# Gates ahead of the second pass, all state steps inside its last 50 products with double buffers, attention's early loads over four tiles

## The chip, the cores and the metric

The kernel runs on one core of a Trainium2 chip. The metric is the device time of one execution in microseconds. Engines are named as in the profile: PE (TensorE, matmuls), PEld (its weight loads), DVE (VectorE), ACT (ScalarE), POOL (GpSimd) and SP (SyncE, which here only issues transfers).

## The reference

The input x has 2048 tokens of 1024 channels, in float32. Two blocks follow each other; the change lies in the second, a norm followed by this mixer (cut):

```python
def hybrid_mixer(h, w_in, b_in, conv_w, conv_b, rpb, ml_norm_w, w_out):
    proj = h @ w_in + b_in
    (na_q, na_k, na_v, na_z, ml_q, ml_k, ml_v, ml_o, ml_z,
     i_f, f_f, i_b, f_b) = jnp.split(proj, split_idx, axis=-1)   # 9 x 512 columns, 4 x 4
    na_out = neighbourhood_attention(na_q, na_k, na_v, rpb) * jax.nn.silu(na_z)
    qk = jax.nn.silu(centred_short_conv(jnp.concatenate([ml_q, ml_k], axis=-1), conv_w, conv_b))
    mq, mk = jnp.split(qk, 2, axis=-1)
    ...
    h_fwd = mlstm_chunkwise(mq, mk, mv, i_f, f_f)
    h_bwd = flip(mlstm_chunkwise(flip(mq), flip(mk), flip(mv), flip(i_b), flip(f_b)))
    ...
    return jnp.concatenate([na_out, ml_out], axis=-1) @ w_out

def mlstm_chunkwise(q, k, v, i_pre, f_pre):
    ...
    def step(carry, inp):
        C, n, m = carry
        k_c, v_c, a_c, bl_c = inp
        m_new = jnp.maximum(bl_c + m, jnp.max(a_c, axis=-1))
        decay = jnp.exp(bl_c + m - m_new)
        w = jnp.exp(a_c - m_new[..., None])
        C_new = decay[..., None, None] * C + jnp.einsum('bhs,bhse,bhsd->bhed', w, v_c, k_c)
        ...
```

## The kernel before, in words

The projection `h @ w_in` is class `Proj`. Its work is one list of items, `Proj.work`, which is written out in `__init__` and which every engine's code walks in the same order. There are three kinds of items. A row item (`mv`, `nv` or `mo` with a number m) computes 128 tokens by 512 columns in 24 pieces of work on PE, each of the eight k tiles by three matmuls (high and low parts of both operands, `mm3`, L158 to L160). A `gates` item computes the 16 gate columns for 512 tokens. A product is one of seven matrix products, twelve times `mm3`'s set for four k tiles each, that together make one quad, a quarter-size block product of q, k or z columns; `products(ps)` gives 12 quads, 84 items, for one half of the tokens. The list runs: mv0 to mv7, gates, nv0 to nv7, mo0 to mo7, the 84 products of the first half; then, from item `second` on, mv8 to mv15, gates 2 and 3, nv8 to nv15, from item `c0[1]` on the 84 products of the second half, and from item `mo0` on the rows mo8 to mo15. The second half's products are four quads of mk and nz columns, four of nk and nq, four of mq and mz. The first attention scores are issued inside the last mo row.

In a row item DVE splits weights into high and low parts (`split_low`, L1592) for the items ahead, then adds the bias to the row's sums (L2025, into `pg`), then makes further splits (`op`, `ring`). ACT takes the sigmoid of an mo row (L1904) and POOL stores it (L2143). In a product item POOL, DVE and ACT join the products and run the short convolution.

The mLSTM's gates and chunk states are computed inside this list, as `ticks`: after item n every engine runs the ticks that `ticks[n]` names. `plan_ticks` fills this table. Ticks 0 to 17 are small steps of class `Gates`: scans on DVE, exponentials on ACT, and transposes or broadcasts by PE, of 128x128 tiles or less, that go through one bank. PE's code of a tick may wait for DVE's tick of the same item, and the other way round. Ticks 18 and up are the 31 steps of class `States`, sixteen backward and fifteen forward in time. In the tick of step s, PE first does the product of step s-1 (L2882, four heads, `banks<-swv,skT` or `skC`) and then, for the first sixteen, four transposes of the k tile of step s (L2894). ACT copies the turned k out to `skT` and stores it to `kTD`; later steps load it back. POOL weighs the v tile (L2863, `swv<-sv,wT`), after the product of the step before has ended, since there is one `swv`. DVE adds the product to the decayed state (L2844), and SP stores the state to `CD`. SP loads k (`skC<-mk`) and v (`sv<-mv`) for a step; there is one buffer of each, so the load of k waits for the transposes of the step before, and that of v for its weighing. These loads stand in SP's single queue between the weight loads (`praw<-in_w_in`) of the products.

Two row-item ticks differ: from mo0 on a row has two ticks, one after the fourth k tile, in the middle of the row, and one after the row.

Attention's first loads are `Attention.early_sp`, called by SP with the number i of the mo row: at i = 0 all its q, k tiles (`hd`), at 1 the bias tables (`tab`), at 4 z and v.

Of the kernel before, what the change touches and what calls it, by code (L numbers as in the profile page):

```python
# [1236 lines left out]
class Proj:  # L1237
# [9 lines left out]
    def __init__(self, k, banks, out, gw):  # L1247
# [39 lines left out]
        work += [("mv", m) for m in range(8, NT)] + [("gates", 2), ("gates", 3)] + [("nv", m) for m in range(8, NT)]  # L1287
# [58 lines left out]
    def plan_splits(self):  # L1346
# [35 lines left out]
        put(pre, r + 7, rows(4, 0, 8))  # L1382
# [87 lines left out]
    def plan_ticks(self):  # L1470

        c0 = self.c0[1]
        at = [c0 + 2 * i for i in range(18)] + [c0 + 36 + 2 * i for i in range(11)] + [c0 + 59 + 3 * i for i in range(9)]
        self.ticks = {n: [i] for i, n in enumerate(at)}
        t = len(at)
        for m in range(7):
            self.ticks[self.mo0 + m] = [t + 2 * m, t + 2 * m + 1]
        self.ticks_sp = {}
        order = sorted(self.ticks)
        for a, b in zip(order, order[1:]):  # L1480
            self.ticks_sp.setdefault(a + 1 if a + 1 < b else b, []).extend(self.ticks[b])
        self.ticks_sp.setdefault(order[0], []).extend(self.ticks[order[0]])
# [234 lines left out]
    def sp(self, e, att, states):  # L1717
# [3 lines left out]
        for n, x in enumerate(self.work):  # L1721
# [46 lines left out]
            if n == second + 9:  # L1768
                w.wait_ge(*self.row_step.ge(32))
                self.load_bias(e, 0, "mo")  # L1770
            if n == self.c0[1] + 77:
                self.load_h(e, w, 8)
            if n >= mo0:
                att.early_sp(e, w, n - mo0)
            for t in self.ticks_sp.get(n, ()):
                states.sp(e, w, t)
# [98 lines left out]
    def act(self, e, att, states):  # L1875
# [3 lines left out]
        for n, x in enumerate(self.work):  # L1879
# [5 lines left out]
            if n == 0:  # L1885
                out.last_act(e, w)
            out.tail_turn(e, w, n)
# [104 lines left out]
    def dve(self, e, att, states):  # L1992
# [4 lines left out]
        for n, x in enumerate(self.work):  # L1997
# [7 lines left out]
            if n == 0:  # L2005
                out.last_dve(e, w)
            for ps, q, t in self.tasks(n):
                self.join(e, w, ps, q, t)
# [172 lines left out]
    def pe(self, e, att, states):  # L2181
# [3 lines left out]
        for n, x in enumerate(self.work):  # L2185
# [21 lines left out]
            elif row:  # L2207
# [5 lines left out]
                for y in range(KT):  # L2213
# [28 lines left out]
            for tick in self.ticks.get(n, ())[int(row):]:  # L2242
                states.pe(e, w, tick)
# [12 lines left out]
class Attention:  # L2256
# [340 lines left out]
class Gates:  # L2597
# [6 lines left out]
    def __init__(self, k, ident, const, pG):  # L2604
        self.k, self.ident, self.const, self.pG = k, ident, const, pG
        self.X = {n: k.at(n, 96 + 0.5 * x, [P, P]) for x, n in enumerate(("I", "F", "lf", "b", "u", "M", "nN", "w", "em"))}
        self.ones, self.zero = k.at("gones", 100.5, [P, P]), k.at("gzero", 101, [P, P])
        self.R, self.dg, self.L = k.at("R", 101.5, [1, 4, P]), k.at("dg", 103.5, [P, 2, P]), k.at("L", 104.5, [P, 8])
        self.i_in, self.f_in, self.n_st = k.dsem("i_in"), k.dsem("f_in"), k.dsem("n_st", "pool")
        self.pre, self.v, self.post, self.g_full = k.sem("g_pre"), k.sem("g_step"), k.sem("g_post"), k.sem("g_full")  # L2610

# [123 lines left out]
class States:  # L2735
# [5 lines left out]
    def __init__(self, k, proj, ident):  # L2741
        self.k, self.proj, self.ident = k, proj, ident

        self.kC, self.kT = k.at("skC", 96, [P, 4, P]), k.at("skT", 98, [P, 4, P])
        self.v, self.wv = k.at("sv", 100, [P, 4, P + 1]), k.at("swv", 102.03125, [P, 4, P + 1])
        self.state = [k.at(f"state{i}", 104.0625 + 2.03125 * i, [P, 4, P + 1]) for i in range(2)]
        b = [proj.banks[i] for i in proj.reserved]
        self.pT, self.pU = b[0], b[1:3]
        self.k_in, self.v_in, self.kt_in = k.dsem("sk_in"), k.dsem("sv_in"), k.dsems("skt_in", 2)
        self.kt_st, self.cd_st = k.dsem("kt_st"), [k.dsem("cd_st"), k.follow(proj.out.mixer.c_in, 1)]  # L2750
# [3 lines left out]
        self.g0, self.s0 = 1, 18  # L2754

# [4 lines left out]
    def keys(self, s):  # L2760

        return self.kT if s <= NT or s % 2 == 0 else self.kC

    def done(self, w):

        w.wait_ge(*self.g.v.ge(Gates.DONE))
        w.wait_ge(*self.g.n_st.ge(Gates.STORES))
# [11 lines left out]
    def sp(self, e, w, n):  # L2779
        k, proj = self.k, self.proj  # L2780
        if n == self.g0 - 1:
            w.wait_ge(*proj.full.ge(proj.c0[1]))
# [4 lines left out]
        if 0 <= s < self.STEPS:  # L2787
            c, _, i = self.at(s)
            cs = slice(c * P, (c + 1) * P)
            if s == 0:  # L2790
                self.done(w)
                proj.stored_all(w, "mk")
# [54 lines left out]
    def pool(self, e, w, n):  # L2847
        if n == self.g0 - 1:
            w.wait_ge(*self.proj.full.ge(self.proj.c0[1]))
# [3 lines left out]
        if s == 0:  # L2853
            self.done(w)
            e.memset(self.v[:, :, P:P + 1], 1.0).then_inc(*self.g.const.inc())
            w.wait_ge(*self.g.const.last())
        if 0 <= s < self.STEPS and s != NT - 1:
            c, d, i = self.at(s)
            w.wait_ge(*self.v_in.ge(i + 1))
# [3 lines left out]
            e.tensor_tensor(self.wv[:], self.v[:], wT[:, 4 * d:4 * d + 4, c:c + 1].to_broadcast([P, 4, P + 1]),  # L2863
                            ALU.mult).then_inc(*self.weighed.inc())

    def pe(self, e, w, n):
# [20 lines left out]
        if 0 <= s < NT:  # L2887
            w.wait_ge(*self.k_in.ge(s + 1))
# [4 lines left out]
            for h in range(4):  # L2893
                t = e.transpose(self.pT[:, h * P:(h + 1) * P], self.kC[:, h, :], self.ident[:])  # L2894
# [574 lines left out]
def whole(k):  # L3469

    k.gates_out = [k.at(n, 204.75 + 0.5 * i, [P, 8, NT]) for i, n in enumerate(("wT", "uT", "eT", "mpB", "dcB"))]
    with ExitStack() as ctx:
# [15 lines left out]
        with k.nc.Block() as block:  # L3488
# [33 lines left out]
            k.retire(ended + proj.loads())  # L3522
# [74 lines left out]
```

## Time and profile before

| what | us |
|---|---|
| median of 3 runs (1904.11 to 1905.24) | 1905.05 |
| the profiled execution | 1903.02 |
| its span in the profile | 1901.2 |

| engine | busy us | share of the span |
|---|---|---|
| PE | 1830.1 | 96% |
| DVE | 1165.1 | 61% |
| ACT | 756.8 | 40% |
| POOL | 741.6 | 39% |

The busy shares are averages over stages with different limits. A wait is read from the stage in which it stands: the views below give, for a stretch of time or a group of instructions, how long an engine was busy, how long it stood still before an instruction, and what ended that. The granted clock is the share of TensorE's full 2.4 GHz that it was given.

### The profile page before, as it was taken

How to read it: one execution, taken by the hardware profiler on the slowest of the kernel's cores; microseconds unless marked ns; L12 is line 12 of the kernel's file. 1: busy time of each engine (PE TensorE's matmuls, PEld its weight loads, DVE VectorE, ACT ScalarE, POOL GpSimd, SP SyncE). 2: the span in 40 equal slices, each digit the busy share in tenths (PEclk: the TensorE clock that was granted, in tenths of full speed). 3: DMA queues.
4: the chain of work that ended last, by engine and by line, in shares of the span. 5: the costliest groups of instructions: out<-in, count | busy, mean ns of one | idle time of the engine just before them, and what ended most of it. 6: DMA issues, size and time to landing. Idle time of an engine off the chain costs nothing.

```text
span 1901.2 us, 27025 instructions
## 1 busy us (share of the span) xinstructions
PE 1830.1 (96%) x9747; PEld 1500.1 (79%) x9747; DVE 1165.1 (61%) x2348; ACT 756.8 (40%) x1552; POOL 741.6 (39%) x1037
## 2 busy tenths in 40 slices
PE   9999999999999999999999999999578999999998
PEld 8888888888887788888877877778456777788886
DVE  6556565675666343767653686657423777777765
ACT  7321111133444222544442354334203667655552
POOL 2112223233642243444524455544114777544442
PEclk9999999999999999999999999999778999999999
DMA  6223142367986732333584235776753776867663
GB/s 198 91 78 118 62 133 81 106 207 221 308 308 230 245 92 73 109 118 115 155 270 163 74 107 166 229 223 202 227 186 112 240 229 231 270 217 238 228 227 111
DMA packets 261521, 332.48 MB, mean 175 GB/s; under 512 B 43270, under 2 KB 175270, under 8 KB 261356
## 3 DMA queue, kind: packets, MB, share of 16 engines
q1 hardware_dynamic: 230876, 244.75, 41.7%
q0 software_dynamic: 23600, 77.61, 11.4%
q10 hardware_dynamic: 6912, 8.39, 1.3%
q8 instruction: 78, 1.28, 0.3%
q14 instruction: 55, 0.45, 0.1%
HBM read 223.61 MB, written 107.54 MB: 174 GB/s over the span
## 4 chain that ended last, share of the span: by engine, by line
PE 88%; DMA 3%; DVE 3%; POOL 2%; issue 1%; SPq 1%; ACT 1%; POOLq 0%; DVEq 0%; ACTq 0%
PE banks L158 24%; PE banks L160 24%; PE banks L159 24%; PE banks L2592 3%; PE banks L2555 2%; PE banks L2574 2%; PE banks L3189 1%; PE banks L3191 1%; PE banks L2882 1%; DMA skC<-mk 1%; DMA sv<-mv 1%; PE banks L3159 1%; PE banks L247 1%; PE banks L1122 1%; PE banks L2575 1%
## 5 line engine op out<-in xcount | busy, mean ns | idle before, releaser
L158 PE MATMUL banks<-op,ring 128*128 128x512 f32 x672 | 267.2, 398 | 3.1 <-DVE pg L1938 1.6
L160 PE MATMUL banks<-op,ring 128*128 128x512 f32 x672 | 264.2, 393 | 0.0
L159 PE MATMUL banks<-op,ring 128*128 128x512 f32 x672 | 264.1, 393 | 0.0
L158 PE MATMUL banks<-hT,wu 128*128 128x512 f32 (+1 forms) x528 | 204.6, 387 | 0.9 <-DVE wu L525 0.6
L160 PE MATMUL banks<-hT,wu 128*128 128x512 f32 (+1 forms) x528 | 202.3, 383 | 0.0
L159 PE MATMUL banks<-hT,wu 128*128 128x512 f32 (+1 forms) x528 | 202.2, 383 | 0.0
L158 PEld LDWEIGHTS banks<-op,ring 128*128 128x128 f32 x672 | 127.0, 189 | 31.6 <-DVE pg L1938 2.0
L160 PEld LDWEIGHTS banks<-op,ring 128*128 128x128 f32 x672 | 126.9, 189 | 28.4
L159 PEld LDWEIGHTS banks<-op,ring 128*128 128x128 f32 x672 | 127.1, 189 | 27.0
L1973 DVE SCALAR_TENSOR_TENSOR ca<-cu,cw,ca 128x512 f32<-128x512 f32 (+2 forms) x128 | 113.5, 887 | 35.8 <-ACT ca L1831 34.6
L1592 DVE TENSOR_TENSOR ring<-praw,ring 128x512 fp32r<-128x512 f32 x160 | 130.8, 841 | 5.6 <-ACT ring L1587 5.3
L158 PE MATMUL banks<-ring,op 128*128 128x512 f32 x320 | 126.5, 395 | 1.8 <-DVE ring L1592 1.8
L160 PE MATMUL banks<-ring,op 128*128 128x512 f32 x320 | 126.4, 395 | 0.0
L159 PE MATMUL banks<-ring,op 128*128 128x512 f32 x320 | 126.2, 394 | 0.0
L2025 DVE TENSOR_TENSOR pg<-banks,br 128x512 f32<-128x512 f32 x48 | 33.1, 689 | 150.7 <-PE banks L160 131.6
L158 PEld LDWEIGHTS banks<-hT,wu 128*128 128x128 f32 x528 | 99.2, 188 | 25.4 <-ACT ub L483 4.3
L1587 ACT ACTIVATE ring<-praw 128x512 fp32r<-128x512 f32 x160 | 97.0, 622 | 54.1 <-PE banks L160 48.6
L160 PEld LDWEIGHTS banks<-hT,wu 128*128 128x128 f32 x528 | 99.2, 188 | 19.5
L159 PEld LDWEIGHTS banks<-hT,wu 128*128 128x128 f32 x528 | 99.3, 188 | 18.4
L2416 ACT ACTIVATE p<-s,ast 128x480 f32<-128x480 f32 (+1 forms) x128 | 83.7, 655 | 53.2 <-DVE ast L2456 53.1
L158 PE MATMUL banks<-ws,ys 128*128 128x512 f32 x256 | 100.5, 393 | 0.0
L160 PE MATMUL banks<-ws,ys 128*128 128x512 f32 x256 | 99.8, 390 | 0.0
(315 smaller groups left out, 4268.8 us busy)
## 6 DMA issues: line engine op xcount, KB each, us to landing
opraw<-hT SPq DMA_DIRECT2D x17, 1024.0 KB, 10.1
wa<-in_w_ada SPq DMA_DIRECT2D x48, 256.0 KB
praw<-in_w_in SPq DMA_DIRECT2D x12, 1024.0 KB, 8.8
praw<-in_w_in SPq DMA_DIRECT2D x24, 512.0 KB, 4.0
praw<-in_w_in SPq DMA_DIRECT2D x48, 256.0 KB, 3.8
yT<-sg POOLq DMA_DIRECT2D x32, 256.0 KB, 3.1
oraw<-yT SPq DMA_DIRECT2D x32, 256.0 KB, 5.5
xr<-in_x SPq DMA_DIRECT2D x16, 512.0 KB, 5.1
```

The source lines that it names most:

```text
L158: e.matmul(ps, lh, rh, start=first, stop=False, skip_group_check=more)
L159: e.matmul(ps, lh, rl, start=False, stop=False, skip_group_check=more)
L160: return e.matmul(ps, ll, rh, start=False, stop=last, skip_group_check=more)
L247: t = e.transpose(self.tp[m][g][:, j * P:(j + 1) * P], self.x[m][:, (4 * g + j) * P:(4 * g + j + 1) * P], self.ident[:])
L1587: e.activation(h, src, ACT.Copy).then_inc(*self.hi.inc())
L1592: e.tensor_tensor(l, src, h.bitcast(F32), ALU.subtract).then_inc(*self.lo.inc())
L1973: e.scalar_tensor_tensor(out=ca[x][:, left:right], in0=cu[x][:, left + y:right + y], scalar=self.cw[:, y, ch:ch + 1], in1=ca[x][:, left:ri ...
L2025: e.tensor_tensor(self.buf[b][:], self.pg(n), self.br[:, int(name == "nv"), :], ALU.add).then_inc(*self.row_step.inc())
L2416: e.activation(self.pr[n % 8][:, 0:N], self.sr[n % 4][:, 0:N], ACT.Exp, bias=self.st[:, n, 0:1], scale=-1.0, accum_out=self.st[:, n, 1:2]) ...
L2555: t = e.matmul(self.pS[(2 * p + hh) % 4][:, 0:N], b[r, q, (2 * i + a) * P:(2 * i + a + 1) * P], keys, start=x == 0, stop=x == 2)
L2574: e.transpose(self.pT[x][:, j * P:(j + 1) * P], probs[:, 160 * j:160 * j + P], self.ident[:])
L2592: t = e.matmul(self.pO[d, 0:P], v, self.ptr[(2 * q + hh) % 4][r, j * P:(j + 1) * P], start=(j == 0), stop=(j == nb))
```

## The change

Five things. (1) In the work list, gates 2 and 3 move from behind mv15 to between mv11 and mv12, and the bias and row splits that depend on the place move with them. (2) The 18 gates ticks move from the first 36 products to the ten items mv14 to nv15, in groups of one to three. Their tiles lie elsewhere, over buffers that products use, so ACT and DVE wait for the gates' end at the first product. (3) The 31 steps' ticks stand at products 34 to 82 of the second half, three products for two steps; none is left in the mo rows, and the tick in the middle of a row is gone. (4) `skC` and `sv` are double, each with a semaphore of its own, so a load waits for the step before the last; SP issues it about two ticks ahead. (5) Attention's `hd` loads are issued over the first four mo rows, one column each, z and v at the fifth, the tables at the sixth; SP's state ticks come ahead of them.

```diff
-        work += [("mv", m) for m in range(8, NT)] + [("gates", 2), ("gates", 3)] + [("nv", m) for m in range(8, NT)]
+        work += [("mv", m) for m in range(8, 12)] + [("gates", 2), ("gates", 3)] + [("mv", m) for m in range(12, NT)]
+        work += [("nv", m) for m in range(8, NT)]
...
-        c0 = self.c0[1]
-        at = [c0 + 2 * i for i in range(18)] + [c0 + 36 + 2 * i for i in range(11)] + [c0 + 59 + 3 * i for i in range(9)]
...
+        r, c0 = self.second + 8, self.c0[1]
+        gates = ((0, 1, 2), (3, 4), (5,), (6, 7), (8, 9), (10,), (11,), (12, 13, 14), (15,), (16, 17))
+        self.ticks = {r + i: list(ts) for i, ts in enumerate(gates)}
+        at = [c0 + 34 + 3 * i // 2 for i in range(33)]
+        self.ticks_sp = {r - 1: [0]}
+        for i, n in enumerate(at):
+            self.ticks[n] = [18 + i]
+            self.ticks_sp.setdefault(at[i - 2] + 1 if i > 1 else c0 + 32, []).append(18 + i)
...
+            if n == self.c0[1]:
+                states.g.done(w)
...
-                    if y == 3 and n >= self.mo0:
-                        for tick in self.ticks.get(n, ())[0:1]:
-                            states.pe(e, w, tick)
...
-        if i == 0:
+        if i < 4:
             w.wait_ge(*proj.full.ge(proj.mo0))
...
-                if j[0] == "q":
+                if j[0] == "q" and j[2] == i:
                     self.load(e, w, 0, j)
-        if i == 1:
+        if i == 5:
...
             if s < NT:
-                if s >= 1:
-                    w.wait_ge(*self.turned.ge(s))
-                e.dma_start(self.kC[:], k.s["mk"].rearrange("(h d) t -> d h t", d=P)[:, :, cs]).then_inc(*self.k_in.inc())
+                if s >= 2:
+                    w.wait_ge(*self.turned.ge(s - 1))
+                e.dma_start(self.kC[s % 2][:], k.s["mk"].rearrange("(h d) t -> d h t", d=P)[:, :, cs]).then_inc(*self.k_in[s % 2].inc())
...
-                if i >= 1:
-                    w.wait_ge(*self.weighed.ge(i))
-                e.dma_start(self.v[:, :, 0:P], k.s["mv"][cs, :].rearrange("t (h e) -> t h e", h=4)).then_inc(*self.v_in.inc())
+                if i >= 2:
+                    w.wait_ge(*self.weighed.ge(i - 1))
+                e.dma_start(self.v[i % 2][:, :, 0:P], k.s["mv"][cs, :].rearrange("t (h e) -> t h e", h=4)).then_inc(*self.v_in[i % 2].inc())
```

Three places in the engines' order of instructions, lines with + standing only in the change, lines with - only in the kernel before, the numbers behind a name being the buffer's own. The first is PE's order in the row nv9, between that row's last matmuls and the first ones of nv10 (a `ring` tile holds a weight part, an `op` tile the tokens):

```order
 L159 MATMUL banks<-ring_194_150,op_179_135 128x512
 L160 MATMUL banks<-ring_194_150,op_179_135 128x512
+L2714 MATMUL banks<-ident_58,L_203 1x128
+L2717 MATMUL banks<-ident_58,L_203 1x128
 L158 MATMUL banks<-ring_196_152,op_172_128 128x512
 L159 MATMUL banks<-ring_196_152,op_172_128 128x512
```

Two gates steps of PE, which stood two products apart, now stand one behind the other; the second writes the same bank, which DVE empties in between.

The second is DVE's order in the change around the row nv15, the last before the products:

```order
L1590 TENSOR_TENSOR ring7_195_151<-pg3_214_170,ring7_195_151 128x512
L1590 TENSOR_TENSOR ring8_196_152<-praw1_206_162,ring8_196_152 128x512
L1590 TENSOR_TENSOR ring0_188_144<-praw1_206_162,ring0_188_144 128x512
L1590 TENSOR_TENSOR ring1_189_145<-pg3_214_170,ring1_189_145 128x512
L1590 TENSOR_TENSOR ring2_190_146<-praw1_206_162,ring2_190_146 128x512
L1590 TENSOR_TENSOR ring3_191_147<-praw1_206_162,ring3_191_147 128x512
L2027 TENSOR_TENSOR pg4_215_171<-banks_6,br_217_173 128x512
L1590 TENSOR_TENSOR op128_178_134<-opraw128_186_142,op128_178_134 128x1024
L2708 COPY mpB_4_52<-banks_6 128x128
L2708 COPY dcB_5_53<-banks_6 128x128
```

The two copies, the last gates steps, stand behind the row's splits, its bias add (L2027) and one op split; before they stood among the products.

The third is PE's order in the products, at a place where the second half of the steps' work now stands:

```order
 L159 MATMUL banks<-op_179_135,ring_195_151 128x512
 L160 MATMUL banks<-op_179_135,ring_195_151 128x512
+L2896 MATMUL banks<-swv_187,skT_184 128x129 x4
+L2908 MATMUL banks<-ident_58,skC_250_182 128x128 x4
 L158 MATMUL banks<-op_174_130,ring_188_144 128x512
 L159 MATMUL banks<-op_174_130,ring_188_144 128x512
```

and the same engine's order in an mo row, between its fourth and fifth k tile:

```order
 L159 MATMUL banks<-late_204_160,op_179_135 128x512
 L160 MATMUL banks<-late_204_160,op_179_135 128x512
-L2882 MATMUL banks<-swv_185,skT_183 128x129 x4
 L158 MATMUL banks<-late_197_153,op_172_128 128x512
 L159 MATMUL banks<-late_197_153,op_172_128 128x512
```

A state's product (L2882 before, L2896 in the change) leaves the mo rows, and stands with the transposes (L2894 before, L2908 in the change) after a product that had no tick.

## Rows read from the trace of the kernel before

**Rows 1.** The page's part 4: shares of the chain that ended last

```profile
PE 88%; DMA 3%; DVE 3%; POOL 2%; issue 1%; SPq 1%; ACT 1%; POOLq 0%; DVEq 0%; ACTq 0%
```

**Rows 2.** Windows, three stages: us; busy PE, PEld, DVE, ACT, POOL; PEclk, DMA share, GB/s

```profile
745.70:978.60 232.90, 231.40 (x1009) 189.40 (x1008) 165.34 (x251) 112.34 (x196) 102.71 (x105) 1.00 0.44 137
1074.50:1347.40 272.90, 260.43 (x1223) 214.63 (x1222) 187.98 (x352) 124.32 (x217) 125.26 (x134) 0.99 0.57 179
1347.40:1457.50 110.10, 72.19 (x309) 58.81 (x307) 28.89 (x79) 14.70 (x25) 23.90 (x32) 0.77 0.56 177
```

**Rows 3.** Groups by line, 960 to 1460: busy, mean ns; idle before, releaser

```profile
L2882 PE MATMUL banks<-swv,skT 128*128 128x129 f32 x184 | 29.6, 311 | 37.2 <-POOL swv L2863 37.2
L2894 PE MATMUL banks<-ident,skC 128*128 128x128 f32 x64 | 10.3, 285 | 10.9 <-DMA skC<-mk 10.9
```

**Rows 4.** Timeline, mo rows: start, duration, engine, line; idle before, releaser

```profile
1383.21 0.69 DVE L2025 TENSOR_TENSOR pg<-banks,br 128x512 f32<-128x512 f32 x1 [7.27 <-PE banks L160]
1385.70 1.06 POOL L2863 TENSOR_TENSOR swv<-sv,wT 128x516 f32<-128x516 f32 x1
1386.81 2.09 PE L2882 MATMUL banks<-swv,skT 128*128 128x129 f32 x8 [3.64 <-POOL swv L2863]
...
1373.21 2.09 PE L2882 MATMUL banks<-swv,skT 128*128 128x129 f32 x8 [18.38 <-POOL swv L2863]
```

**Rows 5.** Timeline of PE: first nv row, first product, first attention scores

```profile
1030.27 0.39 PE L158 MATMUL banks<-ring,op 128*128 128x512 f32 x1
...
1074.48 0.39 PE L158 MATMUL banks<-op,ring 128*128 128x512 f32 x1
...
1449.89 1.16 PE L2555 MATMUL banks<-hd 64*128 64x320 f32 x12
```

**Rows 6.** The chain that ended last: a state's tick in the products

```profile
1194.81 0.89 PE banks L2882 x8
1195.71 0.44 PE banks L2894 x4
```

**Rows 7.** Windows of the second products, columns as in rows 2

```profile
1184.50:1194.50 10.00, 7.37 (x39) 6.08 (x38) 2.89 (x7) 4.02 (x7) 2.69 (x3) 1.00 0.65 194
1204.50:1214.50 10.00, 6.26 (x34) 5.14 (x33) 3.76 (x10) 2.23 (x4) 3.89 (x5) 1.00 1.04 327
1214.50:1224.50 10.00, 10.00 (x44) 8.26 (x44) 3.60 (x7) 3.91 (x7) 4.13 (x4) 0.83 0.65 201
1264.50:1274.50 10.00, 8.96 (x46) 7.38 (x45) 3.12 (x6) 3.88 (x7) 5.18 (x6) 1.00 1.06 290
1184.50:1284.50 100.00, 89.10 (x447) 74.81 (x446) 58.34 (x121) 36.91 (x67) 47.47 (x51) 0.97 0.74 227
```

**Rows 8.** Transfers of the second products: issues, KB each, us to landing; one landing

```profile
praw<-in_w_in SPq DMA_DIRECT2D x10, 512.0 KB, 3.9
...
skC<-mk SPq DMA_DIRECT2D x16, 256.0 KB, 3.7
...
nkh<-cu POOLq DMA_DIRECT2D x8, 256.0 KB, 4.2
...
1206.70 6.40 DMA skC<-mk
```

**Rows 9.** Timeline of DVE at nv15's end

```profile
1079.18 0.68 DVE L2025 TENSOR_TENSOR pg<-banks,br 128x512 f32<-128x512 f32 x1
...
1079.78 1.21 DVE L1592 TENSOR_TENSOR op<-opraw,op 128x1024 fp32r<-128x1024 f32 x1
```

**Rows 10.** Timeline of DVE, gates steps 6 and 7

```profile
1112.54 0.27 DVE L2670 COPY R<-banks 1x128 f32<-1x128 f32 x1
...
1123.96 0.77 DVE L2675 TENSOR_TENSOR_SCAN R<-R 1x16 f32<-1x16 f32 x8
...
1125.01 0.17 DVE L2681 COPY R<-R 1x60 f32<-1x60 f32 x1
```

**Rows 11.** Transfers from 1340 to 1460: issues, KB each, us to landing

```profile
tab<-Z SPq DMA_DIRECT2D x8, 120.0 KB, 3.8
```

More of the change, by code:

```diff
@@ L1381, in plan_splits @@
         put(post, r + 2, [("gates", 1)])
-        put(pre, r + 7, rows(4, 0, 8))
+        put(pre, self.item[("mv", NT - 1)], rows(4, 0, 8))
         for i in range(8):
@@ L1767, in sp @@
                 self.load_sums(e, w, 1)
[L1768 removed]
+            if n == second + 10:
                 w.wait_ge(*self.row_step.ge(32))
@@ L1772, in sp @@
                 self.load_h(e, w, 8)
+            for t in self.ticks_sp.get(n, ()):
+                states.sp(e, w, t)
             if n >= mo0:
                 att.early_sp(e, w, n - mo0)
-            for t in self.ticks_sp.get(n, ()):
-                states.sp(e, w, t)
             if x[0] == "nv":
@@ L2006, in dve @@
                 out.last_dve(e, w)
+            if n == self.c0[1]:
+                states.g.done(w)
             for ps, q, t in self.tasks(n):
@@ L2241, in pe @@
             out.tail_pe(e, w, n)
-            for tick in self.ticks.get(n, ())[int(row):]:
+            for tick in self.ticks.get(n, ()):
                 states.pe(e, w, tick)
@@ L2742, in __init__ @@
         self.k, self.proj, self.ident = k, proj, ident
-        self.kC, self.kT = k.at("skC", 96, [P, 4, P]), k.at("skT", 98, [P, 4, P])
-        self.v, self.wv = k.at("sv", 100, [P, 4, P + 1]), k.at("swv", 102.03125, [P, 4, P + 1])
-        self.state = [k.at(f"state{i}", 104.0625 + 2.03125 * i, [P, 4, P + 1]) for i in range(2)]
+        self.kC, self.kT = [k.at(f"skC{i}", (96, 22)[i], [P, 4, P]) for i in range(2)], k.at("skT", 98, [P, 4, P])
+        self.v, self.wv = [k.at(f"sv{i}", 100 + 2.03125 * i, [P, 4, P + 1]) for i in range(2)], k.at("swv", 104.0625, [P, 4, P + 1])
+        self.state = [k.at(f"state{i}", 106.09375 + 2.03125 * i, [P, 4, P + 1]) for i in range(2)]
         b = [proj.banks[i] for i in proj.reserved]
         self.pT, self.pU = b[0], b[1:3]
-        self.k_in, self.v_in, self.kt_in = k.dsem("sk_in"), k.dsem("sv_in"), k.dsems("skt_in", 2)
-        self.kt_st, self.cd_st = k.dsem("kt_st"), [k.dsem("cd_st"), k.follow(proj.out.mixer.c_in, 1)]
+        mixer = proj.out.mixer
+        self.k_in, self.v_in = [k.dsem("sk_in"), k.follow(mixer.rawg2_in, 1)], [k.dsem("sv_in"), k.follow(mixer.graw_in, 4)]
+        self.kt_in = k.dsems("skt_in", 2)
+        self.kt_st, self.cd_st = k.dsem("kt_st"), [k.dsem("cd_st"), k.follow(mixer.c_in, 1)]
         self.turned, self.kt_out, self.weighed = k.sem("s_turned"), k.sem("kt_out"), k.sem("s_weighed")
@@ L2754, in __init__, with loads @@
         self.g0, self.s0 = 1, 18
+    def loads(self):
+        return self.k_in + self.v_in + self.kt_in + [self.g.i_in, self.g.f_in]
     def at(self, s):
@@ L2781, in sp @@
         if n == self.g0 - 1:
-            w.wait_ge(*proj.full.ge(proj.c0[1]))
+            for lane in range(3):
+                proj.stored(w, (0, NQ - 1, lane))
             proj.stored_all(w, "gates")
@@ L2791, in sp @@
                 self.done(w)
+                w.wait_ge(*proj.full.ge(proj.c0[1]))
                 proj.stored_all(w, "mk")
@@ L2848, in pool @@
         if n == self.g0 - 1:
-            w.wait_ge(*self.proj.full.ge(self.proj.c0[1]))
+            for lane in range(3):
+                self.proj.stored(w, (0, NQ - 1, lane))
             self.g.consts(e, w)
@@ L2854, in pool @@
             self.done(w)
-            e.memset(self.v[:, :, P:P + 1], 1.0).then_inc(*self.g.const.inc())
+            w.wait_ge(*self.proj.full.ge(self.proj.c0[1]))
+            for i in range(2):
+                e.memset(self.v[i][:, :, P:P + 1], 1.0).then_inc(*self.g.const.inc())
             w.wait_ge(*self.g.const.last())
@@ L3520, in whole @@
             k.emit(block, sp, act, dve, pool, pe)
-            k.retire(ended + proj.loads())
+            k.retire(ended + proj.loads() + states.loads())
             att.late_signals()
```

31 lines of the change are left out of this document (12 added, 19 removed).

## The prediction

> **What bounds the kernel now.** I began with the chain of work that ended last: PE makes 88% of it [rows 1], so the time is that of PE's matmuls plus the places where PE stands still or runs slowly. The windows by stage [rows 2] show where that is. The first pass's 84 products take 232.9 us, all but 1.5 of them busy, at a granted clock of 1.00. The second pass's 84 take 272.9 us, with 12.5 us idle. The last eight "mo" rows take 110.1 us, busy for 72.2, at a mean clock of 0.77, between 1.2 and 2.4 GHz.
>
> The idle time before PE by line [rows 3] names the waits: 37.2 us of it before the states' products (L2882), for POOL's weighing of v, and 10.9 us before the states' transposes (L2894), for the load of k. The timeline of one mo row [rows 4] shows why the first repeats. Each mo row has two steps. DVE's bias add of the row ends at 1383.90, ACT's sigmoid and POOL's store of mo follow in turn, and only behind that store, at 1385.70, does POOL weigh v for the step; PE starts its product at 1386.81, after 3.64 us of standing still. Once the wait is 18.38 us (that step's v was queued behind attention's early loads); six such waits make the 37.2.
>
> **What a clean stage would take.** Eight nv rows, which have as many matmuls as eight mo rows, take 1074.48 - 1030.27 = 44.2 us [rows 5], 5.53 a row. A clean product takes (232.9 - 1.5)/84 = 2.755 [rows 2]. A step's product is 0.89 and its four transposes 0.44 [rows 6].
>
> **mo stage: -64.7.** The window now holds 13 state products (104 records of eight each; 17 of the 30 stand ahead of it). Without them it needs 44.2 for the rows and 1.2 for the attention scores that already stand there [rows 5]: 45.4 (an estimate from those rows). 110.1 - 45.4 = 64.7. Of this 37.2 is idle time, 11.6 the 13 products at 0.89, and the remaining 16 is clock. With no state ticks left in mo rows nothing there makes PE wait for POOL.
>
> **Second products: +5.3.** Three parts are known. The 13 products come here: 13 x 0.89 = +11.6. The waits for k go: -10.9, since with two skC a load is issued once the transposes of two steps earlier are done. The clock lost with two of those waits returns: in the window 1214.5 to 1224.5, behind 3.74 us of idle time (10.00 less 6.26 busy in the window before), the mean clock is 0.83, so 1.7 us are lost in 10; twice that is -3.4. A wait of 2.63 us (10.00 - 7.37) is followed by nothing of the kind [rows 7].
>
> The unknown is the traffic, X. All 31 steps now stand 1.5 products apart, and the 16 that transpose lie beside the nk and nq quads. Each of these steps moves k, v, the turned k and a state: four pieces of 256 KB, 16.8 MB together. 24 products beside them are 3.4 quads, each loading 1.05 MB of weights (two pieces of 512 KB, or as much in others) and storing 2.1 MB (nkh as in [rows 8]; nkl, nqh and nql alike, so 32 x 256 KB over four quads): 10.8 MB. So 27.6 MB in 24 x 2.755 + 16 x 1.33 = 87.4 us of PE work, 316 GB/s. The trace has windows of 10 us at 327 and 290 GB/s, where the DMA engines are full (share 1.04 and 1.06), but 227 over the hundred microseconds around them, at a share of 0.74 [rows 7]. Bounds: at 327 the transfers take 84 us and X is 0; at 290, 95 and X = +8; at 227, 122 and X = +34. I take +8: with two buffers the queue stays filled, as in the full windows, and 290 is the lower of these; the 227 holds time in which the queue was empty because the one buffer was. A single k landing took 6.40 us at the worst place [rows 8]; the load is now issued some 3.4 us behind a tick and needed 11.8 behind it (the next two ticks lie 4.1 and 6.8 us on, 2.755 and 5.51 with 1.33 each, and a product of 0.89 precedes the transposes), so landings up to 8.4 us cost nothing, except at a quad's own load, where about 3.6 us of that are used up. Sum: 11.6 - 10.9 - 3.4 + 8 = +5.3.
>
> The Trainium skill, page "DMA: Bandwidth & Descriptors", section "Specifications", gives about 358 GB/s as the limit of one core's HBM traffic; by it 27.6 MB take 77 us (an estimate), X is 0 and the sum 8 us lower, 1855. No window here reaches it, and the measured rows decide.
>
> **Rows: +17.7.** The gates' own matmuls only move. But their chain of small steps, PE to DVE and back, now runs in row items, one to three steps in each, where before each had two products (5.5 us) to itself. Where PE and DVE steps of one item depend on each other, PE stands until DVE comes to its step, and DVE first does that row's bias add, which waits for the row's last matmul, and the split of one op tile: 0.68 + 1.21 [rows 9]. Four items are of that kind:
> - nv9 and nv13 wait for one copy, 0.27 [rows 10], behind these: 2.2 each.
> - nv10 waits for eight scans and the copies behind them, 1123.96 to 1125.18, 1.2 [rows 10]: 3.1.
> - nv15 is last in the stage. There DVE is late already: its bias add begins at 1079.18, 4.7 us after nv15's matmuls ended [rows 5, 9], since it first splits weights for the products. Then 0.68, 1.21 and 0.27: PE waits for the copy until 1081.26, 6.8.
>
> Together 14.3. Waits of 3.1 and 6.8 us are of the size of the one that lost 1.7 us of clock [rows 7], 3.4 for both: +17.7. Below, the cost is nothing if DVE reaches its steps before the row ends, but the bias add, in front of them in DVE's order, waits for the row itself; above, DVE's splits slowed by POOL would add 1 or 2 us. PE's row rate does not suffer elsewhere: between them its splits run on.
>
> **At nothing.** ACT's and DVE's new wait for the gates' end, at the first product: the last gates step is in nv15, an item ahead of it in each engine's order; behind it are queued the conv tasks of the first quad, which need the second product. The bias load one item later has rows to spare. Attention's loads: its 32 head tiles came in one go and are now issued over four items, the tables at the sixth (3.8 us to landing, eight of them [rows 11]); at 5.53 a row that begins 28.4 us after mo0, and with what is queued ahead they land about 38 after it (an estimate), where the eighth, with the first scores in it, begins at 39.5; so 0, or up to 5 if the shorter stage leaves the queue behind. SP's queue in the products: its stores of a state wait for DVE's update of the step before, and the weight loads are queued behind them; counted in X.
>
> **Sum.** 17.7 + 5.3 - 64.7 = -41.7. The profiled execution took 1903.0, so 1861.3; it lies 2.0 below the median 1905.05, so I forecast 1863.
>
> **The rivals.**
> - B, the gates' waits hide (DVE ahead of the rows, as a queue of small copies might be): 1863 - 17.7 = 1845. For it: PE waited for DVE nowhere in the nv rows before. Against: the bias add's place in DVE's order. Chance 0.10.
> - C, transfers bound: the second buffers give no bandwidth, the mean 227 GB/s holds, X is 24 to 34, and the time 1879 to 1889. For it: a share of 0.74 over 100 us already, with fewer steps in it. Against: the windows at 290 and 327. Chance 0.20. The Trainium skill, page "DMA: Bandwidth & Descriptors", section "Issuing engines are not separate DMA queues", says that transfers started by several engines run on the same 16 DMA engines and interleave; by that rule a second buffer starts a load sooner and gives it no rate, and the full windows agree.
> - D, the other side: steps one product apart bring the mo rows' wait back. POOL weighs a step's v once the product before has ended, and has its own stores and conv work ahead. If that costs per pair what it did per mo row, 3.65 of idle time and about 2.7 of clock (13.6 us between two waits [rows 4] less 5.53, 1.78 and 3.65), the 15 pairs cost 95 and the time is 1958. It decides from 2.8 us a pair, 41.7/15. For it: one weighed buffer only. Against: the weighing is 1.06 of 2.755 + 1.33, and none of the 37.2 stands in the products, the six waits of the mo rows make all of it. Chance 0.05.
> - E, the tables late by up to 5: 1863 to 1868, chance 0.05.
>
> **How the numbers follow.** My forecast has 0.60, with its own range 1855 (X = 0) to 1875 (half of the way to C). The range over the cases is 1845 to 1888: the forecast, B, E, and C up to X = 33; the rest of C and D are left out. A difference of 0.2%, 3.8 us, is about what can be told from none. Every case but D is far faster: faster 0.95, slower 0.04, same 0.01 (D at half its price).
>
> **What would show it.** In the profile after, PE's waits in the mo stage gone and its clock at 1.00, some 45 us from mo0 to attention's scores; waits of 2, 3, 2 and 7 us released by DVE in nv9, nv10, nv13 and nv15; transposes without a wait for skC save near quad loads; windows near 300 GB/s between products 34 and 58. The prediction is wrong if POOL's weighing releases PE in pairs, if PE waits for weights (op or ring) in the products, or if attention's first scores come late.

## The result: a gain of 19 us, not of 42

The changed kernel takes 1885.66 us in the median (four runs, 1883.46 to 1888.07), the kernel before 1904.58 beside it: 0.9907 of the time, 95% interval 0.9885 to 0.9928. The direction was forecast, the size was not: 1863 was predicted, and less than half of the gain came.

The profiled run took 1888.07, 14.95 less than that of before. Three windows of the changed kernel are the three stages of the prediction's sum (us; busy PE, PEld, DVE, ACT, POOL; clock, DMA share, GB/s): the second pass's rows, its products, and the mo rows.

```profile
978.90:1106.80 127.90, 105.89 (x430) 80.98 (x429) 66.38 (x87) 28.51 (x41) 40.52 (x39) 0.93 0.39 125
1106.80:1396.30 289.50, 276.64 (x1314) 229.37 (x1314) 193.15 (x365) 115.23 (x204) 131.13 (x135) 0.97 0.64 199
1396.30:1442.50 46.20, 45.42 (x207) 36.69 (x206) 14.10 (x27) 14.81 (x26) 10.68 (x20) 1.00 0.71 222
```

For the products and the mo rows, [rows 2] has the windows of before; that of the row stage was

```profile
978.60:1074.50 95.90, 95.90 (x418) 75.55 (x418) 43.56 (x50) 20.96 (x29) 36.13 (x27) 1.00 0.51 163
```

PE was busy in all of it, at a clock of 1.00. So the rows grew by 32.0, the products by 16.6, and the mo rows lost 63.9. That is -15.3, and the whole difference but for 0.4. The mo term came out as worked out. The rows and the products took back 48.6 where 23.0 had been forecast.

PE's waits in these stages, by what released them (us in total, times, longest; a part):

```profile
PE banks L2896 <- POOL swv L2877: 9.3, 5, 2.8
PE banks L2730 <- DVE mpB L2708: 6.5, 1, 6.5
PE banks L2714 <- DVE L L2670: 4.9, 1, 4.9
PE banks L158 <- DVE ring L1590: 4.2, 3, 1.8
PE banks L2721 <- DVE R L2685: 3.0, 1, 3.0
PE banks L2726 <- DVE uT L2698: 2.0, 1, 2.0
PE banks L2908 <- DMA skC<-mk: 2.0, 1, 2.0
...
PE banks L2717 <- DVE R L2674: 1.3, 1, 1.3
```

The 37.2 us before the states' products [rows 3] have become 9.3, the 10.9 for k have become 2.0. In the row stage there are six kinds of waits, 21.9 us together. Four of them were forecast: L2717 in nv9 (1.3), L2721 in nv10 (3.0), L2726 in nv13 (2.0), L2730 in nv15 (6.5), 12.8 where 14.3 was worked out. Two were not: 4.2 us for `ring`, the split weights of nv8, and 4.9 for `L`, the gates' scans. DVE's timeline there (start, duration, engine, line):

```profile
1025.81 14.14 DVE L1590 TENSOR_TENSOR ring<-praw,ring 128x512 fp32r<-128x512 f32 x8
...
1041.69 5.02 DVE L2659 TENSOR_TENSOR u<-I,b 128x128 f32<-128x128 f32 x1
1046.74 4.98 DVE L2663 TENSOR_TENSOR_SCAN M<-gzero,u 64x128 f32<-64x128 f32 x2
```

The eight splits of nv's weights took 14.14 us: one took 5.35, two 2.85, the other five 0.68 or 0.69. A 128x128 subtraction took 5.02. POOL's timeline says what ran beside them:

```profile
1027.27 2.42 POOL L2043 TENSOR_TENSOR opraw<-opraw,opraw 128x1024 f32<-128x1024 f32 x1
1029.64 2.41 POOL L2044 TENSOR_TENSOR opraw<-opraw,opraw 128x1024 f32<-128x1024 f32 x1
1032.12 2.70 POOL L2046 TENSOR_TENSOR opraw<-opraw,opraw 128x1024 f32<-128x1024 f32 x1
1034.90 2.69 POOL L2048 TENSOR_TENSOR opraw<-opraw,opraw 128x1024 f32<-128x1024 f32 x1
...
1041.82 2.37 POOL L2043 TENSOR_TENSOR opraw<-opraw,opraw 128x1024 f32<-128x1024 f32 x1
1044.14 2.40 POOL L2044 TENSOR_TENSOR opraw<-opraw,opraw 128x1024 f32<-128x1024 f32 x1
1046.63 2.40 POOL L2046 TENSOR_TENSOR opraw<-opraw,opraw 128x1024 f32<-128x1024 f32 x1
1049.10 2.34 POOL L2048 TENSOR_TENSOR opraw<-opraw,opraw 128x1024 f32<-128x1024 f32 x1
```

These are the half sums of the tokens for the next products (`plan_sums`), eight of them from 1027.27 to 1051.44. The subtraction on DVE begins 0.13 us before the fifth and ends 0.2 us behind the sixth. In the kernel before, the same eight splits took 5.60 and were over at 1023.74, and the sums start at 1029.25:

```profile
1018.14 5.60 DVE L1592 TENSOR_TENSOR ring<-praw,ring 128x512 fp32r<-128x512 f32 x8
...
1040.10 5.23 DVE L1592 TENSOR_TENSOR op<-opraw,op 128x1024 fp32r<-128x1024 f32 x1 [3.41 <-ACT op L1587]
```

```profile
1029.25 2.41 POOL L2041 TENSOR_TENSOR opraw<-opraw,opraw 128x1024 f32<-128x1024 f32 x1
```

The sums hindered DVE there too, an op split (5.23 at 1040.10), but PE did not wait for it. Two things changed. The two gates items, 7.4 us of PE time, stood between mv15 and nv8, so that nv8's first matmul came 6.5 us behind the last split (1030.27, [rows 5]). And the place of the sums is counted in items (`second + 9`, see e3_sums_early): that item was the second of the gates items and is now mv15, in which DVE makes the splits.

The clock followed the waits. Three stretches of the row stage, columns as above:

```profile
1030.60:1041.60 11.00, 6.79 (x21) 4.60 (x20) 10.94 (x10) 4.03 (x6) 7.20 (x4) 0.78 0.40 103
...
1054.20:1067.40 13.20, 8.81 (x29) 6.04 (x29) 5.06 (x17) 0.00 (x0) 0.00 (x0) 0.75 0.21 59
...
1100.00:1112.00 12.00, 5.61 (x14) 4.55 (x15) 6.48 (x7) 2.10 (x3) 3.10 (x3) 0.72 0.34 93
```

PE's busy time of the stage rose by 10.0 us (95.9 to 105.89), of which some 1.5 are the gates' matmuls that came in. The other 8.5 are for the greater part matmuls at 1.2 GHz; weighed by the granted clock, PE's busy time there lost some 7 (an estimate).

### The profile page after: what moved, and what is told of

The parts are those of the page before. It is cut to its first block, busy times and chain, and to the rows that moved or that the text cites. A ratio compares the mean times of both kernels' runs of the same rounds, so it can differ in the third digit from the quotient of the medians.

```text
span 1886.3 us, 27028 instructions
## 1 busy us (share of the span) xinstructions
PE 1829.8 (97%) x9747; PEld 1498.8 (79%) x9747; DVE 1178.6 (62%) x2348; ACT 753.6 (40%) x1551; POOL 737.0 (39%) x1038
## 4 chain that ended last, share of the span: by engine, by line
PE 85%; DVE 5%; issue 3%; POOL 3%; DMA 3%; ACT 1%; SPq 0%; POOLq 0%; DVEq 0%; ACTq 0%
PE banks L158 23%; PE banks L160 23%; PE banks L159 23%; PE banks L2591 3%; PE banks L2554 2%; PE banks L2573 2%; PE banks L3203 1%; PE banks L3205 1%; PE banks L2896 1%; DVE ring L1590 1%; PE banks L247 1%; PE banks L3173 1%; PE banks L1122 1%; PE banks L2574 1%; DVE op L1590 1%
## 5 line engine op out<-in xcount | busy, mean ns | idle before, releaser
L158 PEld LDWEIGHTS banks<-op,ring 128*128 128x128 f32 x672 | 128.6, 191 | 30.1 <-DVE ca L1942 1.9
L160 PEld LDWEIGHTS banks<-op,ring 128*128 128x128 f32 x672 | 128.0, 190 | 28.7
L159 PEld LDWEIGHTS banks<-op,ring 128*128 128x128 f32 x672 | 128.6, 191 | 27.1
L1590 DVE TENSOR_TENSOR ring<-praw,ring 128x512 fp32r<-128x512 f32 x160 | 140.3, 904 | 5.8 <-ACT ring L1585 5.2
L158 PE MATMUL banks<-ring,op 128*128 128x512 f32 x320 | 130.3, 407 | 6.0 <-DVE ring L1590 6.0
L159 PE MATMUL banks<-ring,op 128*128 128x512 f32 x320 | 128.6, 402 | 0.0
L160 PE MATMUL banks<-ring,op 128*128 128x512 f32 x320 | 128.5, 402 | 0.0
L2027 DVE TENSOR_TENSOR pg<-banks,br 128x512 f32<-128x512 f32 x48 | 33.1, 690 | 138.2 <-PE banks L160 124.0
L160 PEld LDWEIGHTS banks<-hT,wu 128*128 128x128 f32 x528 | 99.3, 188 | 19.6
```

The source lines that it names most:

```text
L158: e.matmul(ps, lh, rh, start=first, stop=False, skip_group_check=more)
L159: e.matmul(ps, lh, rl, start=False, stop=False, skip_group_check=more)
L160: return e.matmul(ps, ll, rh, start=False, stop=last, skip_group_check=more)
L1590: e.tensor_tensor(l, src, h.bitcast(F32), ALU.subtract).then_inc(*self.lo.inc())
L2027: e.tensor_tensor(self.buf[b][:], self.pg(n), self.br[:, int(name == "nv"), :], ALU.add).then_inc(*self.row_step.inc())
```

## The experiments

The theory was that the whole loss lies in the row stage and has two parts, the wait for the one bank through which the gates' steps pass, and POOL's sums beside DVE's splits and scans; the states' half should then be worth more alone than the change is. The first rival was that the states' steps in the products, or their traffic, cost what was missing. Times are medians, differences between experiments those of medians; each stands beside runs of the kernel before on its chip, 1904.6 to 1905.7.

**e1_states_only: the states' half alone.** The work order, the gates' tiles and the waits for their end are those of before; the gates' ticks stand in products 0 to 28.

```diff
-        r, c0 = self.second + 8, self.c0[1]
-        gates = ((0, 1, 2), (3, 4), (5,), (6, 7), (8, 9), (10,), (11,), (12, 13, 14), (15,), (16, 17))
-        self.ticks = {r + i: list(ts) for i, ts in enumerate(gates)}
+        c0 = self.c0[1]
+        self.ticks = {}
+        for i in range(18):
+            self.ticks.setdefault(c0 + 28 * i // 17, []).append(i)
...
-        self.ticks_sp = {r - 1: [0]}
+        self.ticks_sp = {c0: [0]}
```

> The states' half of the change alone: work order, place of the gates' tiles and waits for their end as in the kernel before; the 18 gates steps stand in products 0 to 28 of the second half, one to a product (28i//17), so that they are over when the states' first loads are issued; states' steps, double buffers and attention's loads as in the change. Theory (the gates in the row items lose the 32 us by which the rows grew, the states' half gains 63 in the mo rows and gives 16 back in the products): 63 - 17 = 46 below before, 1856 to 1862, with no idle time of PE in the nv rows. Rival (the row stage was lengthened by something else, or gates steps at this pace make PE wait in the products as they did in rows): 1875 or more.

Measured: 1855.81, 0.9746 of before (0.9730 to 0.9761), 30 us below the whole change. Its windows of the same three stages, rows, products, mo rows:

```profile
978.30:1074.10 95.80, 95.80 (x417) 75.57 (x416) 43.51 (x50) 20.97 (x29) 36.05 (x27) 1.00 0.52 163
1074.10:1363.20 289.10, 273.89 (x1326) 225.84 (x1326) 204.82 (x404) 124.02 (x217) 138.55 (x148) 0.99 0.65 201
1363.20:1409.40 46.20, 45.42 (x207) 36.69 (x206) 14.12 (x27) 14.84 (x26) 10.97 (x20) 1.00 0.71 222
```

The row stage is back at its 95.8, and the products, with all the gates' steps in them again, are no longer than in the change. So moving the gates bought nothing in the products and cost the rows 32.

**e2_gates_only: the gates' half alone.** The kernel before with the new work order, the gates' tiles and ticks in the rows, and DVE's and ACT's wait at the first product; the states' ticks stay.

```diff
+        r, c0 = self.second + 8, self.c0[1]
+        gates = ((0, 1, 2), (3, 4), (5,), (6, 7), (8, 9), (10,), (11,), (12, 13, 14), (15,), (16, 17))
...
+        self.ticks.update({r + i: list(ts) for i, ts in enumerate(gates)})
+        self.ticks_sp[r - 1] = [0]
```

> The gates' half alone: gates 2 and 3 between mv11 and mv12, the 18 steps in the ten row items, as in the change; the states' steps, single buffers and attention's loads as before. Theory (the row stage alone loses 32 us, the products win 1.4 for the steps that left them): 1933 to 1937. Rival 1 (my prediction's row term, 17.7, and the rest of the loss came with the states): 1919 to 1923. Rival 2 (the gates cost nothing by themselves): 1903 to 1907.

Measured: 1940.62, 1.0185 of before (1.0169 to 1.0201), slower by 36. The row stage takes 128.0 us, as in the change, and the forecast's 17.7 is refuted:

```profile
978.40:1106.40 128.00, 106.01 (x431) 80.99 (x429) 66.41 (x87) 28.51 (x41) 40.52 (x39) 0.93 0.40 125
```

It is 4 us above the time expected: its waits for k come to 14.3 instead of 10.9, and its longest in the mo rows is 19.6 instead of 18.38. Why these grew stays open.

**e3_sums_early: POOL's sums at the gates items.**

```diff
-        at = {11: [("t", 0, 0)], 13: [("t", 0, 1)], self.second + 9: [("t", 1, 0)], self.second + 11: [("t", 1, 1)]}
+        at = {11: [("t", 0, 0)], 13: [("t", 0, 1)], self.second + 4: [("t", 1, 0)], self.second + 5: [("t", 1, 1)]}
```

> The change with POOL's eight half sums of the tokens (opraw, 2.4 to 2.7 us each) issued at the two gates items instead of at mv15 and nv9, so that they end before DVE splits nv's weights and runs the gates' scans. Theory (DVE operations of two tensors take up to eight times as long while POOL runs such a sum, and that makes PE wait for ring and for L): the waits for ring (4.2 us) and most of that for L (4.9, to about 2.2) go, with the clock lost behind them, 8 to 12 us in all: 1874 to 1878. Rival (PE's waits are the turnaround of the dependent steps, and POOL's sums only coincide): 1884 to 1887, with the wait for ring still there.

Measured: 1883.95, 0.9885 (0.9869 to 0.9902), a miss. The scans ran freely (0.42 us each), but POOL works in order, and the sums stood ahead of the gates' stores. These came 11 and 19 us later, ACT's gates step waited for them until 1037, its conversions of nv8's weights waited behind that step, and PE stood still before nv8:

```profile
PE banks L158 <- DVE ring L1590: 11.8, 1, 11.8
```

So the run does not tell the time that POOL's sums cost; the next one has them in another place.

**e5_sums_mv12: POOL's sums behind the gates' stores.** The same line with `self.second + 6` and `self.second + 7`.

> The change with POOL's half sums at mv12 and mv13, behind the stores of the gates (with the sums ahead of them, at the gates items, those stores came 20 us late and PE then waited 11.8 us for ring). Theory (POOL's sums stretch DVE's splits and scans, and that alone makes PE wait at nv8 and for L): no wait for ring above 1 us, that for L at about 2, and the clock lost behind them back: 8 to 12 us below the change, 1874 to 1878. Rival (a row without gates work in front of nv8 is too short for its eight splits whatever POOL does): a wait for ring of 4 us or more, 1882 or more.

Measured: 1874.48, 0.9842 (0.9816 to 0.9868), 11 us below the change, as expected. DVE's timeline now reads:

```profile
1025.43 10.95 DVE L1590 TENSOR_TENSOR ring<-praw,ring 128x512 fp32r<-128x512 f32 x8
...
1038.12 0.29 DVE L2659 TENSOR_TENSOR u<-I,b 128x128 f32<-128x128 f32 x1
1038.45 0.87 DVE L2663 TENSOR_TENSOR_SCAN M<-gzero,u 64x128 f32<-64x128 f32 x2
```

The subtraction takes 0.29 in place of 5.02, two scans 0.87 in place of 4.98, with no sum running on POOL; the wait for L is gone. The splits, still beside the last three sums (to 1032.8), take 10.95, and a wait for ring of 1.7 is left, so that expectation (below 1) held only in part.

**e4_gate_banks: three banks for the gates.** The change with the PE steps of the gates writing to the states' three banks in turn; the semaphore values that guarded the one bank follow.

```diff
-        self.g = Gates(k, ident, k.sem("g_const"), self.pT)
+        self.g = Gates(k, ident, k.sem("g_const"), b[:3])
...
-            w.wait_ge(*v.ge((32, 34)[x]))
-            e.matmul(pG[:, 0:P], self.ones[:], self.dg[:, x, :], start=True, stop=True).then_inc(*self.g_full.inc())
+            w.wait_ge(*v.ge((32, 33)[x]))
+            e.matmul(pG[x][:, 0:P], self.ones[:], self.dg[:, x, :], start=True, stop=True).then_inc(*self.g_full.inc())
```

> The change with the gates' PE steps writing to three banks in turn (the three that are reserved for the states) instead of one, so that a PE step does not wait until DVE has emptied the bank of the step before; the order is unchanged. Theory (the waits in nv9, nv13 and nv15 are for the bank): 1.3, 2.0 and 6.5 us of PE's waits go, and what the clock lost behind the last, some 2: 1873 to 1877. Rival (DVE is late with the copies anyway and PE waits for it at the next place): 1883 to 1887.

Measured: 1872.65, 0.9831 (0.9816 to 0.9846), 13 us below the change: the waits of 1.3, 2.0 and 6.5 are gone, and the rest, some 3, is clock: the low clock from 1105 on, behind nv15's wait in the change, is not there.

**e10_banks_sums: e4 and e5 together.**

> The whole change with the three banks for the gates (e4_gate_banks) and POOL's half sums at mv12 and mv13 (e5_sums_mv12) together. Theory (the row stage's 32 us are these two, and the scans' turnaround at nv10): the two savings, 13 and 11 us, add: 1860 to 1865, with some 5 us of waits left in the nv rows. Rival (one hides the other): 1869 to 1875.

Measured: 1860.05, 0.9764 (0.9747 to 0.9782). The two savings, 13.0 and 11.2, add (25.6). The row stage and what is left of its waits:

```profile
978.30:1082.10 103.80, 99.76 (x431) 77.57 (x429) 47.29 (x82) 26.30 (x38) 37.47 (x37) 0.98 0.48 152
```

```profile
PE banks L2721 <- DVE R L2685: 3.1, 1, 3.1
...
PE banks L158 <- DVE ring L1590: 1.0, 1, 1.0
```

So of the 32 us that the row stage lost, 24 are these two (127.9 to 103.8); the rest of the saving lies in the products, which no longer begin at a low clock. The 8 us left are 4.1 of waits, the gates' own 1.5 and some 2 of clock.

**e6_single: the states' half with single buffers.**

```diff
-        self.kC, self.kT = [k.at(f"skC{i}", (96, 22)[i], [P, 4, P]) for i in range(2)], k.at("skT", 98, [P, 4, P])
+        self.kC, self.kT = [k.at("skC", 96, [P, 4, P])] * 2, k.at("skT", 98, [P, 4, P])
...
-            self.ticks_sp.setdefault(at[i - 2] + 1 if i > 1 else c0 + 32, []).append(18 + i)
+            self.ticks_sp.setdefault(at[i - 1] + 1 if i else c0 + 32, []).append(18 + i)
```

> The states' half alone (e1_states_only, 1855.8) with single buffers of k and v again, each load behind the use of the step before and issued one tick ahead; ticks in the same items. Theory (at 1.5 products a step a single buffer leaves a load 4.1 us less one use, and loads take 3.7 to 6.4): PE waits 1 to 3 us at nearly each of the 15 close pairs, with clock lost behind some: 1880 to 1900. Rival (moving the steps out of the mo rows brings the whole gain, the second buffers nothing): 1854 to 1860.

Measured: 1884.72, 0.9893 (0.9870 to 0.9915), 29 us above e1_states_only. PE's waits there:

```profile
PE banks L2902 <- DMA skC<-mk: 16.5, 5, 6.6
PE banks L2890 <- POOL swv L2871: 12.1, 10, 2.4
```

With two buffers these are 2.3 and 8.3. There are 15 waits, as many as close pairs were counted, but less even than expected, the longest 6.6; the time is as expected. Of the 29 us, 18.0 are waits. A single buffer also means that a load is issued one tick ahead in place of two, so the two are not told apart. Together they are worth more than the whole change gained.

**e8_loads_back: attention's early loads as before.** `if i < 4` becomes `if i == 0`, the condition on the column goes, and the tables are at `i == 1`.

> The states' half alone with attention's early loads as before: all q and k tiles at the first mo row, the tables at the second. Theory (with no state step in the mo rows nothing there waits for SP's queue, so spreading the loads is worth nothing): 1854 to 1858, mo rows still at 45 to 46 us. Rival (spreading the loads is what frees the mo rows): 1862 or more, with a wait of PE in or behind the mo rows.

Measured: 1855.13, 0.9743 (0.9718 to 0.9767), the mo rows 46.2 us: the same as e1_states_only. The spreading of the loads is worth nothing here: no load of the states is left in the mo rows that could be queued behind them.

**e7_weigh_first: POOL's tick ahead of its stores.**

```diff
+            for t in self.ticks.get(n, ()):
+                states.pool(e, w, t)
             for ps, q, t in self.tasks(n):
                 self.stores(e, w, ps, q, t)
...
-            for t in self.ticks.get(n, ()):
-                states.pool(e, w, t)
```

> The states' half alone with POOL's tick in front of the stores of its item instead of behind them. Theory (of PE's five waits for the weighed v, three stand behind stores that themselves wait for DVE): the waits of 1.68, 2.40 and 0.56 go or shrink below 0.5, those behind POOL's sums (2.85) and a landing (0.77) stay, and the clock behind the second returns: 1848 to 1853. Rival (POOL's weighing is late because of the product before, not of the stores): 1854 to 1858.

Measured: 1862.09, 0.9767 (0.9735 to 0.9799), a miss: not below e1_states_only. The first two waits shrank by only 0.3 and 0.1, to 1.4 and 2.3, and others grew to 3.5 and 3.1 (the last of them is 0.8 in e1_states_only and 2.3 in its repetition, so it varies by itself). The stores were not the cause of the first two. What came before the weighing is seen in the timeline of the changed kernel, ahead of its longest such wait:

```profile
1312.55 1.68 POOL L2060 TENSOR_TENSOR pg<-praw 128x512 f32<-128x512 f32 x1 [2.84 <-issue]
...
1314.31 1.60 POOL L2063 TENSOR_TENSOR praw<-praw 128x512 f32<-128x512 f32 x1
...
1315.87 1.50 POOL L2877 TENSOR_TENSOR swv<-sv,wT 128x516 f32<-128x516 f32 x1
...
1317.42 1.44 PE L2896 MATMUL banks<-swv,skT 128*128 128x129 f32 x5 [2.77 <-POOL swv L2877]
```

POOL makes two sums of weights for the next quad, 3.3 us, and only then weighs v; PE's next state product is one item on. Three of the other four waits (1.7, 2.4 and 0.6) have the same two sums ahead of the weighing, with one or two of POOL's stores in between; ahead of the last (1.9) POOL waited for the load of v.

**e9_other_pairs: the same 33 ticks in other items.** On e1_states_only; of two ticks one product apart the first never stands where POOL makes its two sums, or in the next item, and the gates' ticks are spaced by their scans.

```diff
-        for i in range(18):
-            self.ticks.setdefault(c0 + 28 * i // 17, []).append(i)
-        at = [c0 + 34 + 3 * i // 2 for i in range(33)]
+        for i, n in enumerate((0, 1, 2, 4, 6, 8, 11, 13, 14, 17, 18, 20, 22, 24, 25, 26, 27, 28)):
+            self.ticks.setdefault(c0 + n, []).append(i)
+        at = [c0 + i for i in (34, 36, 37, 39, 40, 42, 43, 45, 46, 48, 50, 51, 52, 54, 56, 57, 58, 60, 61, 63, 64, 65, 67, 68,
+                               70, 71, 72, 74, 75, 77, 78, 80, 82)]
```

> The states' half alone (e1_states_only, 1855.8) with the same 33 state ticks between products 34 and 82 in other items, so that of two ticks one product apart the first never stands in an item in which POOL makes two weight sums (7q+5) or the next; and the gates' steps, still in products 0 to 28, with two products before each PE step that needs DVE's scans. Theory (POOL's sums ahead of the weighing make PE wait, when the next product is one item on; gates steps need some 5 us where scans stand between): the waits of 1.7, 2.4 and 2.8 for POOL and of 1.2 and 1.9 for the gates go, some 8 us with their clock, of which triples of ticks may give back 2 to 3: 1847 to 1852. Rival (POOL is late wherever two steps are close): 1854 to 1860.

Measured: 1851.40, 0.9720 (0.9705 to 0.9735), four runs from 1849.64 to 1853.11, the fastest version here. Its longest waits:

```profile
PE banks L2891 <- issue: 3.0, 1, 3.0
PE banks L158 <- ACT pg L1820: 2.5, 1, 2.5
PE banks L2891 <- POOL swv L2872: 2.2, 2, 1.7
```

The 8.3 us of waits for POOL have become 2.2, with a new one of 3.0 before a state's product, whose releaser is not in the trace. The gates' waits of 1.2 and 1.9 are gone too, but waits of 2.5 and 0.9 among the same products came in their place, so what was gained came from the pairs.

**e11_states_again: e1_states_only once more, on the chip of e9_other_pairs and e10_banks_sums.**

> The states' half alone once more, beside the other two on one chip: 1853 to 1858 by any theory.

Measured: 1857.78, 0.9754 (0.9736 to 0.9772), five runs from 1855.98 to 1861.98. It lies six microseconds above e9_other_pairs, and the two ranges do not meet.

## Why the prediction was wrong

**mo stage, -64.7: right.** 63.9 measured, at a clock of 1.00, in 46.2 us where 45.4 was worked out from the nv rows.

**Rows, +17.7: wrong, 32.0.** This is the step that failed. The term forecast 14.3 us of waits where PE and DVE steps of one item depend on each other, and those came to 12.8, with 6.5 in nv15 against 6.8. The sum held nothing for two things. First, moving the gates items took 7.4 us of PE work out of the place between mv15 and nv8, and put POOL's sums into mv15, beside the splits that had been over before them. Second, "DVE's splits slowed by POOL would add 1 or 2 us" stood above the term and not in it: a DVE operation with two inputs in SBUF that met a sum of POOL's did not run somewhat slower, it waited for the whole of it, and in two places for two of them, 0.29 us becoming 5.02 and 0.68 becoming 5.35. Together 9.1 us of waits more, and some 8.5 of slower matmuls, most of it clock, instead of 3.4. That POOL's sums make these operations long, e5_sums_mv12 shows; what the missing 7.4 us would cost without them, no run shows. The same shape stood in the trace of before (an op split of 1.21 took 5.23 at 1040), where it cost nothing; I did not ask what else DVE would have to do at that time. The Trainium skill, page "SBUF — State Buffer", section "Who interferes with whom", states that a DVE instruction with two SBUF inputs contends with a GpSimd instruction that reads SBUF, and that the later of the two blocks until the first has finished. The trace agrees on the blocking, 5.02 against 0.29, but not plainly on the order: the subtraction's record begins 0.13 us before that of the fifth sum, and it waited out this sum and the next.

**Products, +5.3: wrong by less, 16.6.** The 13 products came (11.6, less the gates' 1.5). The waits for k fell by 8.9, not 10.9. X, the traffic, was set at 8 and showed as that k wait of 2.0 and as one late v: rival C did not happen, with 304 GB/s over the 40 us from 1245. (The prediction's "No window here reaches it" holds for [rows 7] alone: the trace of before has 365 GB/s over the 7.4 us from 1001.0, so 327 was no upper bound.) In its place came 9.3 us of waits for POOL's weighing, at five places, the late v's 1.9 among them: rival D, in five of its pairs and at 1.9 us of idle time each instead of 3.65, and one of the signs of being wrong that the prediction named. That 9.3 is near the 8 set for X is chance. And the clock was not given back (-3.4) but lost again: PE's busy time grew by 16.2 us where some 10 of matmuls came in, so about 6. Weighed by the granted clock, the change lost 9 there and the kernel before 3 (estimates). Of the 9, the first 2.5 stand behind nv15's wait; the rest is behind waits shorter than those that the prediction charged with it: 2.0 for k, 2.8 and 1.9 for POOL, with the clock at 0.50 over 1279.2 to 1282.5, 1316.8 to 1323.5 and 1385.1 to 1388.3. The stretch behind nv15:

```profile
1106.80:1112.00 5.20, 5.20 (x14) 4.13 (x14) 0.29 (x1) 0.00 (x0) 0.00 (x0) 0.51 0.67 182
```

**Attention's loads, the new waits, E: right, nothing.** e8_loads_back shows it for the loads; at the wait for the gates' end PE had no idle time (none from 1106.8 to 1165). Rival B (the gates' waits hide) is refuted by e2_gates_only.

The sum that the runs support is -63.9 + 16.6 + 32.0, and the 32.0 can be had back whole, as the states' half alone shows. That 1885.66 lies in the forecast's range of 1845 to 1888 is luck: the upper part of the range stood for rival C.

## What to carry to other kernels

An item that is moved earlier is also a cover that is taken away: ask which engine used its time, here DVE for the splits between mv15 and nv8, before costing the move at nothing. Small steps that pass through one bank, or stand behind a row's bias add in an engine's order, cost a full turnaround each; spread them over items with slack or give them banks of their own (13 us here). And where DVE's two-input work met POOL's sums, the price was the whole sum, so look where the two fall beside each other, by item, not by mean busy share. A place that is counted in items moves when items are moved ahead of it: see what else then runs there.

## What the runs showed of the hardware

A DVE subtraction of 128x128 took 5.02 us and 0.29 with no sum running on POOL; a split of 128x512 took 5.35 (the longest of the eight in the changed kernel) and 0.68. Bias adds, which read one input from a bank, kept their 0.68 to 0.69 beside POOL's sums too (before, at 1048.59).

Whether DVE waited for one sum or for two went with the pause between POOL's sums. Of each four, the second's record begins before the first's ends (1029.64, 1029.69), and a DVE operation that met these two waited out both: 5.35 and 5.02 in the change, 5.23 before. Ahead of the third and the fourth POOL paused for 0.08 us, and a DVE operation got in between them: 2.85 and 2.85 for the splits, 2.56 and 2.39 for the scans.

The clock was 0.78 over the 11 us with the three waits for ring of up to 1.8, and 1.00 over 1205 to 1245, where two waits of 1.7 and 2.4 stand 25 us apart:

```profile
1205.00:1245.00 40.00, 35.94 (x194) 30.22 (x193) 24.35 (x53) 16.23 (x31) 24.71 (x30) 1.00 0.88 274
```
